# Diffusion layer on eight cores: key stage with VectorE's cosine product and splits, token transposes placed between the token sums

### What is the reference?

```python
h  = _rms(x, norm_gain) * (1 + scale) + shift          # hc likewise from ctx
k  = rope(_rms_per_64(h @ W_k) * k_norm_gain)          # context keys: no rotary
q  = rope(_rms_per_64(h @ W_q) * q_norm_gain) * dh**-0.5
w  = softmax(q1 k1^T) - lam * softmax(q2 k2^T)         # differential attention
o_a = w @ (h @ W_v)
f  = lb + (1 - lb) * sigmoid(h @ W_f)                  # forget gates, both directions
S_t = diag(f_t) S_{t-1} + outer(1 - f_t, v_t);  o_t = S_t^T q_t     # forward + backward
ya = _rms(o_a) * (1 - lam_init) * silu(h @ W_zA)
yh = _rms(o_h) * silu(h @ W_zH)
y  = (sigmoid(h @ W_gA) * (ya @ w_ba) + sigmoid(h @ W_gH) * (yh @ w_bh)) @ w_o
x  = x + gate * y
```

### What was edited?

GpSimd no longer writes the lower parts of the gate weights `gA` and `gH`, the cosine product of the keys, or the lower part of `AT`: VectorE does. The token transposes go by channel block instead of token tile: two halves of three tiles each, for block d+1 between the sums of block d, through one PSUM bank for the upper and one for the lower part. The scores have one pair of banks in place of two. The softmax weights and the sums share one buffer by head, the gate accumulators move, and the order of the weight buffers at the end changes.

```diff
@@ steps of the key stage
+    steps.append(("kT", KBLOCKS - 2))
@@ def lower_on_pool(m):
-    return what in ("gA", "gH")
+    return False
@@ buffers
-        gacc = place("gacc", [P, 4, UC], offset=HT + 40960)
+        gacc = place("gacc", [P, 4, UC], offset=HOWN)
-        wtail = [wsplit[0], wsplit_s, wsplit[1], wsplit_w, wsplit[2]]
+        wtail = [wsplit[0], wsplit[1], wsplit[2], wsplit_s, wsplit_w]
@@ TensorE
-            for i in range(2 * TILES):
-                t, part = divmod(i, 2)
-                b = 2 * (i % 3)
-                if i >= 3:
-                    pe.wait_ge(hkl_copied if (i - 3) % 2 else hkh_copied, (i - 3) // 2 + 1)
-                for k in range(KB):
-                    src = hT[:, k, part, t * P:(t + 1) * P].bitcast(F32)
-                    last = nc.tensor.transpose(two(b)[:, k * P:(k + 1) * P], src, ident)
-                last.then_inc(hk_ready, 1)
-                if i in (5, 9):
-                    key_transposes(10 + (i == 9))
+            def h_transposes(d, half):
+                n = 2 * d + half
+                for part, bank, ready, copied in ((0, 5, hkh_ready, hkh_copied), (1, 2, hkl_ready, hkl_copied)):
+                    if n > 0:
+                        pe.wait_ge(copied, n)
+                    elif part:
+                        pe.wait_ge(kblk_copied, KBLOCKS)
+                    else:
+                        pe.wait_ge(intra_used, LEVELS + 1)
+                    for t in range(3):
+                        tile = slice((3 * half + t) * P, (3 * half + t + 1) * P)
+                        last = nc.tensor.transpose(ps[bank][:, t * P:(t + 1) * P], hT[:, d, part, tile].bitcast(F32),
+                                                   ident)
+                    last.then_inc(ready, 1)
+            def scan_sums(d, half):
+                pe.wait_ge(hkh_copied, 2 * d + half + 1)
+                pe.wait_ge(hkl_copied, 2 * d + half + 1)
+                for t in range(3 * half, 3 * half + 3):
+                    if d == 0 and t % 2 == 0:
+                        pe.wait_ge(ATl_ready, t // 2 + 1)
+                    token_sums(d, d, t, ATh[:, t, :], ATl[:, t, :])
             def scores(h):
-                b = 2 + 2 * (h % 2)
-                if h >= 2:
-                    pe.wait_ge(exp_ready, h - 1)
+                if h > 0:
+                    pe.wait_ge(exp_ready, h)
...
+                mm(ps[3], qbd[:, h, :], kT[:, h, 0:512], start=True, stop=True)
...
+            h_transposes(0, 0)
+            h_transposes(0, 1)
+            key_transposes(KBLOCKS - 1)
             for d in range(KB):
-                if d > 0:
-                    scores(d)
+                scores(d)
...
-                token_sums(d, d, ATh, ATl)
+                for half in range(2):
+                    if d + 1 < KB:
+                        h_transposes(d + 1, half)
+                    scan_sums(d, half)
                 if d > 0:
                     weights_T(d - 1)
@@ ScalarE
-                if j == 1:
-                    act.wait_ge(plain_used, len(PLAIN))
-                elif 0 <= j < len(wtail):
-                    act.wait_ge(sum_ready, KB + {0: 3, 2: 6}.get(j, KB))
+                if 0 <= j < len(wtail):
+                    act.wait_ge(sum_ready, KB + {0: 3, 1: 6}.get(j, KB))
...
             for d in range(KB):
                 softmax_exp(d)
+                if d + 1 < KB:
+                    hkh_copy(2 * d + 2)
+                    hkh_copy(2 * d + 3)
                 sum_copy(d)
@@ VectorE, key_norm
-                        last = v.tensor_tensor(rr[:, :, :, b_, :], uu[:, :, :, 1 - b_, :],
-                                               bc(sn[:, :, b_, :].unsqueeze(1), [P, 4, 2, 16]), ALU.mult)
+                        v.tensor_tensor(rr[:, :, :, b_, :], uu[:, :, :, 1 - b_, :],
+                                        bc(sn[:, :, b_, :].unsqueeze(1), [P, 4, 2, 16]), ALU.mult)
+                    last = v.tensor_tensor(maps(cosp[:, at]), maps(unit_k[:, at]),
+                                           bc(cosl[:, 2 * bk + t:2 * bk + t + 1, :], [P, 4, DH]), ALU.mult)
                 link(last)
-                dve.wait_ge(cos_ready, i + 1)
                 v.tensor_tensor(kn[:, s, :], cosp[:], rotp[:], ALU.add).then_inc(kn_ready, 1)
@@ VectorE, before and in the loop
+            hkl_copy(0)
+            hkl_copy(1)
+            for i in range(TILES // 2):
+                dve.wait_ge(ATh_ready, i + 1)
+                at = slice(2 * i, 2 * i + 2)
+                v.tensor_tensor(ATl[:, at, :], AT[:, at, :], ATh[:, at, :].bitcast(F32),
+                                ALU.subtract).then_inc(ATl_ready, 1)
             for d in range(KB):
                 softmax_max(d)
+                if d + 1 < KB:
+                    hkl_copy(2 * d + 2)
                 if d in gate_parts:
                     us, k = gate_parts[d]
                     gate_sums(us, range(k, k + 1))
                 softmax_coef(d)
+                if d + 1 < KB:
+                    hkl_copy(2 * d + 3)
                 if d > 0:
                     wT_lo(d - 1)
                 if d in gate_parts:
@@ GpSimd
-                    if at[0] > 0:
-                        key_cos(at[0] - 1)
...
-            key_cos(KBLOCKS - 1)
```

More of the change, by code:

```diff
@@ L222, in hybrid_layer @@
         xnT = place("xnT", [P, KB, 2, T], offset=HT)
-        wTh = place("wTh", [P, TILES, HO], F32R, offset=HT)
-        wTl = place("wTl", [P, TILES, HO], F32R, offset=HT + 12288)
-        sumH = place("sumH", [P, KB, HO], offset=HT + 24576)
-        gacc = place("gacc", [P, 4, UC], offset=HT + 40960)
+        after_h = nc.alloc_sbuf_tensor_at("after_h", [P, HEADS, HO + 2 * TILES * TOK], F32, offset=HT)
+        sums_w = nc.alloc_sbuf_tensor_at("sums_w", [P, HEADS, HO + 2 * TILES * TOK], F32R, offset=HT)
+        sumH = after_h[:, :, 0:HO]
+        wTh = sums_w[:, :, HO:HO + TILES * TOK].rearrange("p h (t q) -> p h t q", t=TILES)
+        wTl = sums_w[:, :, HO + TILES * TOK:].rearrange("p h (t q) -> p h t q", t=TILES)
+        gacc = place("gacc", [P, 4, UC], offset=HOWN)
         xo = place("xo", [P, KB, TOK], offset=HT + 45056)
@@ L326, in hybrid_layer @@
                                                          sem("rrn_ready"))
-        u_ready, cos_ready, kn_ready = sem("u_ready"), sem("cos_ready"), sem("kn_ready")
+        u_ready, kn_ready = sem("u_ready"), sem("kn_ready")
         kT_ready, kT_copied = sem("kT_ready"), sem("kT_copied")
         ATh_ready, ATl_ready = sem("ATh_ready"), sem("ATl_ready")
-        hk_ready, hkh_copied, hkl_copied = sem("hk_ready"), sem("hkh_copied"), sem("hkl_copied")
+        hkh_ready, hkl_ready = sem("hkh_ready"), sem("hkl_ready")
+        hkh_copied, hkl_copied = sem("hkh_copied"), sem("hkl_copied")
         sum_ready, sum_copied, sum_lower = sem("sum_ready"), sem("sum_copied"), sem("sum_lower")
@@ L418, in _ @@
                 if UNITS[n] == ("v", 0):
-                    sp.wait_ge(hk_ready, 2 * TILES)
+                    sp.wait_ge(hkl_ready, 2 * KB)
                     sp.dma_start(xo[:], a["x_own"]).then_inc(xo_in, 16)
@@ L674, in _ @@
                     mm(ps[5], c["rot"], qu[:], start=True, stop=True).then_inc(qrot_ready, 1)
-            pe.wait_ge(kblk_copied, KBLOCKS)
-            pe.wait_ge(intra_used, LEVELS + 1)
-            for i in range(2 * TILES):
-                t, part = divmod(i, 2)
-                b = 2 * (i % 3)
-                if i >= 3:
-                    pe.wait_ge(hkl_copied if (i - 3) % 2 else hkh_copied, (i - 3) // 2 + 1)
-                for k in range(KB):
-                    src = hT[:, k, part, t * P:(t + 1) * P].bitcast(F32)
-                    last = nc.tensor.transpose(two(b)[:, k * P:(k + 1) * P], src, ident)
-                last.then_inc(hk_ready, 1)
-                if i in (5, 9):
-                    key_transposes(10 + (i == 9))
@@ L692, in token_sums @@
-            def token_sums(d, n, wt_h, wt_l):
-                if n >= 2:
+            def h_transposes(d, half):
[12 more added lines that the diff above has]
+                    last.then_inc(ready, 1)
@@ L695, in token_sums @@
+            def token_sums(d, n, t, wt_h, wt_l):
+                if n >= 2 and t == 0:
                     pe.wait_ge(sum_copied, n - 1)
-                if n >= KB + 2:
+                if n >= KB + 2 and t == 0:
                     pe.wait_ge(sum_lower, n - KB - 1)
[L698 to L701, removed]
@@ L703, in scores @@
-            def scores(h):
-                b = 2 + 2 * (h % 2)
-                if h >= 2:
-                    pe.wait_ge(exp_ready, h - 1)
-                mm(ps[b], qbd[:, h, :], kT[:, h, 0:512], start=True, stop=True)
-                mm(ps[b + 1][:, 0:T - 512], qbd[:, h, :], kT[:, h, 512:T], start=True, stop=True).then_inc(s_ready, 1)
+                last = mm3(ps[n % 2], hk[:, d, 0, t, :], hk[:, d, 1, t, :], wt_h, wt_l, t == 0, t == TILES - 1)
+                if t == TILES - 1:
+                    last.then_inc(sum_ready, 1)
```

(72 more changed lines are left out.)

### Where does the old version spend its time?

The page is one execution under the profiler, slowest core; times in us unless marked ns, Lnnn a source line. Parts: engine busy times, 40 slices in busy tenths (PEclk is TensorE's granted clock), DMA queues, the critical chain, the costliest instruction groups (busy, mean ns, idle before and its releaser), DMA issues.

```text
span 540.3 us, 8860 instructions; the slowest of 8 cores (536.6 to 540.3 us)
## 1 busy us (share of the span) xinstructions
PE 479.1 (89%) x3224; PEld 429.6 (80%) x3224; DVE 345.2 (64%) x464; ACT 240.6 (45%) x334; POOL 143.7 (27%) x108
## 2 busy tenths in 40 slices
PE   0796389799999999999969979898999999989787
PEld 0774369698998898889969969897788898879777
DVE  1476995877668799999283554756656211395964
ACT  2667815832543554433443425236333202358553
POOL 0100410000000001535697994955000000033330
PEclk9999699999999999999997979999999999999899
DMA  7999338745364436366222050310042252567770
GB/s 222 309 280 266 93 96 232 233 140 158 118 194 136 140 118 194 118 199 192 78 74 85 1 155 3 118 39 2 0 157 84 72 176 79 157 222 244 235 233 21
DMA packets 80698, 76.61 MB, mean 142 GB/s; under 512 B 1360, under 2 KB 79632, under 8 KB 80656
## 3 DMA queue, kind: packets, MB, share of 16 engines
q1 hardware_dynamic: 80656, 76.05, 46.9%
HBM read 75.79 MB, written 0.26 MB: 141 GB/s over the span
## 4 chain that ended last, share of the span: by engine, by line
PE 63%; DVE 10%; issue 9%; DMA 6%; ACT 5%; SPq 3%; POOL 3%; DVEq 0%; ACTq 0%; POOLq 0%
PE PS L434 13%; PE PS L435 13%; PE PS L436 13%; DMA wraw_more<-w_mod 4%; PE PS L447 4%; PE PS L448 4%; SPq L414 3%; PE PS L515 3%; ACT wsplit L808 2%; DVE wsplit L1086 2%; PE PS L499 2%; PE PS L716 2%; PE PS L579 2%; PE PS L531 2%; PE PS L578 2%
## 5 line engine op out<-in xcount | busy, mean ns | idle before, releaser
L1086 DVE TENSOR_TENSOR wsplit<-wraw,wsplit 128x2048 fp32r<-128x2048 f32 (+1 forms) x49 | 96.7, 1980 | 37.0 <-ACT wsplit L808 35.9
L808 ACT ACTIVATE wsplit<-wraw 128x2048 fp32r<-128x2048 f32 (+1 forms) x58 | 97.3, 1678 | 16.6 <-DMA wraw<-w_in 9.6
L434 PE MATMUL PS<-hT,wsplit 128*128 128x512 f32 (+1 forms) x192 | 71.2, 371 | 8.5 <-DVE wsplit L1086 7.9
L1459 POOL TENSOR_TENSOR wsplit<-wraw,wsplit 128x2048 fp32r<-128x2048 f32 x9 | 42.2, 4689 | 135.3 <-ACT wsplit L808 135.3
L435 PE MATMUL PS<-hT,wsplit 128*128 128x512 f32 (+1 forms) x192 | 69.5, 362 | 0.0
L436 PE MATMUL PS<-hT,wsplit 128*128 128x512 f32 (+1 forms) x192 | 69.5, 362 | 0.0
L434 PE MATMUL PS<-wsplit,hT 128*128 128x256 f32 x192 | 57.0, 297 | 0.0
L435 PE MATMUL PS<-wsplit,hT 128*128 128x256 f32 x192 | 55.9, 291 | 0.0
L436 PE MATMUL PS<-wsplit,hT 128*128 128x256 f32 x192 | 55.7, 290 | 0.0
L447 PE MATMUL PS<-wsplit,hown 128*128 128x256 f32 x192 | 47.2, 285 | 2.9 <-DVE wsplit L1086 2.9
L434 PEld LDWEIGHTS PS<-hT,wsplit 128*128 128x128 f32 x192 | 37.3, 194 | 15.0 <-issue 9.9
(11 more groups left out here) (253 smaller groups left out, 1094.7 us busy)
## 6 DMA issues: line engine op xcount, KB each, us to landing
wraw<-w_in SPq DMA_DIRECT2D x35, 1024.0 KB, 6.4
wraw<-w_mod SPq DMA_DIRECT2D x10, 1024.0 KB, 9.6
wraw<-w_f SPq DMA_DIRECT2D x8, 512.0 KB, 5.2
wraw<-w_b SPq DMA_DIRECT2D x8, 512.0 KB, 4.2
xt<-tokens SPq DMA_DIRECT2D x3, 1024.0 KB, 12.8
wraw<-w_br_hgrn SPq DMA_DIRECT2D x3, 1024.0 KB, 6.5
wraw<-w_br_attn SPq DMA_DIRECT2D x3, 1024.0 KB, 7.3
wraw<-w_out SPq DMA_DIRECT2D x3, 1024.0 KB, 6.8
```

The lines of the kernel that those rows point to most:

```text
L434: mm(dst, xh, yh, start=first, stop=False)
L808: f(split_buffer(m)[:, 0, :, 0:w], wraw[RAW[n]][:, :, 0:w], ACT.Copy).then_inc(hi_ready, 1)
L1086: v.tensor_tensor(s[:, 1, :, 0:w], wraw[RAW[n]][:, :, 0:w], s[:, 0, :, 0:w].bitcast(F32), ALU.subtract).then_inc(lo_dve, 1)
L1459: g.tensor_tensor(s[:, 1, :, :], wraw[RAW[n]][:], s[:, 0, :, :].bitcast(F32), ALU.subtract).then_inc(lo_pool, 1)
```

### How fast was the old version?

| | |
|---|---|
| time, median of 2 runs | 552.01 us (545.02 and 559.01) |
| profiled execution, its own time | 541.81 us |
| its span | 540.3 us on the slowest of 8 cores (536.6 to 540.3) |
| busy: TensorE / VectorE / ScalarE / GpSimd | 479.1 / 345.2 / 240.6 / 143.7 us |

### What did the forecast say?

TensorE was taken to set the pace nearly everywhere, with room in the key stage. Terms of -9 + 4.5 + 1 = -3.5 us against the 545.0 us run gave 541 us; it predicted 540 us, range 528 to 552.

### Faster or slower?

Change in run time: +2.2%.

The kernel after took 555.11 us (median of 11 runs), the kernel before 543.46 us (median of 10): ratio 1.0218, 95% interval 1.019 to 1.0246. It is about 2.2% slower: a slowdown clear of the noise, with an interval that lies on both sides of 2%. The medians are of all runs, while each ratio leaves out the few in which a part of the chip was granted a lower clock. The profiled execution's own time was 555.11 us, its span 553.5 us on the slowest core (core 4), 544.7 us on the fastest.

A forecast was written before the change was run, and what follows sets the result against it.

The forecast's parts named there:

- What bounds the kernel: Whole kernel: TensorE sets the pace nearly everywhere, 53.0 us of the scan-sum stage's 53.0, with room in the key stage.
- Key stage, -9 us: Key stage, 262 to 357 us: 6 us of TensorE's waits and 3 us of clock come back, -9 us.
- 6.8 us of lost clock: Key stage, 283 to 333 us: granted clock of 0.82 to 0.89 costs about 6.8 us, 3 us of it regained.
- VectorE would have time for it: VectorE pays 2.0 us per split and 0.45 us per cosine half, but loses 18.8 us of waits; its add shrinks.
- The loop, +4 to +5 us: Scan-sum loop with its transposes: +7 us of new waits against 2.6 us to win, net +4 to +5 us.
- a new stall: Loop: after six gate sums the maximum comes late; second half of transposes waits 2 to 3 us, three times, +7 us.
- 2.6 us to be won: Between 357 and 378 us: TensorE busy 18.4 of 21.0 us, so moving 96 transposes between the sums wins only 2.6 us.
- The end, +1 us: End of the kernel: the third weight split now waits for all sums, +1 us.
- The way to the other side: Loop: all eight rounds held about 3 us, key stage gives only 6 us, near 559 us; slower by over 2%: 0.11.

### Why was the prediction wrong?

The forecast was no clear change (540 us, range 528 to 552); measured were 555.11 us against 543.46. The main cause of the slowdown is the order of two engines' queues in the new scan-sum loop. The copies that free the transposes' PSUM banks stand behind the maximum on VectorE and the exponential on ScalarE, so TensorE waits 13.8 us for them (13.3 to 13.9 on the eight cores) and then runs part of the sums at half clock. With the first copy of each round put ahead of the maximum and the exponential, and nothing else altered, the kernel took 539.66 us, 15.5 us less (14.3 us by the ratios to the kernel before in the two sets of runs).

- **What bounds the kernel: right.** TensorE was taken to set the pace, with room in the key stage alone. With only the splits and the cosine product moved, the kernel took 527.12 us (ratio 0.9703), and the time of every later stage stayed within 1 us.
- **Key stage, -9 us: right in mechanism, too small.** The term was 6 us of waits and 3 us of the 6.8 us of lost clock, the rest being left to GpSimd's joins of the scan levels. It measured -15.0 us. TensorE's busy time between 260 and 357 us was 85.73 us; in the 81 us that the same work takes after, it was 79.57. So about 6.2 us came from the clock, now 1.00, and 9.8 us from idle time (97.0 - 85.73 = 11.3 us before, 1.4 us after); these fixed windows add up to slightly more than the stage's median. The joins, left on GpSimd, held TensorE for 1.2 us in place of 5.3. With the splits alone moved, on another chip, the stage took 6.4 us less than in the kernel before; the other 8.5 us came when the cosine product was moved too.
- **VectorE would have time for it: right.** It does 6.6 us of cosine halves, as 415 ns each against the 0.45 us assumed, but its add fell from 2356 to 693 ns each.
- **The loop, +4 to +5 us: the step that failed.** It was the difference of a new stall, three times 2 to 3 us, and 2.6 us to be won. It measured +21.3 us. The chain was named rightly, with gate sums, maximum, exponential and copy in that order, and so was the count of three rounds: rounds 2, 4 and 5 take 12.6 to 12.9 us beside 8.6 us without gate sums. The wait itself was also sized rightly, at 2.8 us. The price of such a round was not: it is 4.1 us, since behind the wait the granted clock falls (0.86 over the round) and matmuls take 0.43 us in place of 0.23. The sum had put the loop's loss of clock at nothing. With six of eight terms of each gate sum left out the kernel took 545.19 us, 9.9 us less. The 2.6 us to be won did not appear: where this stage was shortest with the new loop (copies first, and the wait described below shortened), it still took 76.2 us, against 74.0 before.
- **Round 0 was missing from the sum.** Its maximum starts only at 357.55 us, when VectorE has finished the lower part of `AT`, which the change had moved there from GpSimd; then come a table load of 1283 ns, the exponential and the copy. TensorE waited 4.1 us, and the sums after it ran at half rate too. Leaving the gate sums out didn't remove that wait; putting the copies first did. How much of it the lower part of `AT` makes isn't known, as no run gave that part back to GpSimd.
- **A second wait was missed.** The change puts the transposes of the last key block but one (number 10, counted from 0) ahead of the last own product, where TensorE waits 3.2 us for VectorE to finish that block. Putting them behind the product, with the copies first, left 0.9 us of the wait and shortened the stage from 79.6 to 76.2 us in the median; against the cores whose clock had not fallen behind the wait, it was 2.8 us. So of the 21.3 us the queues' order is 15.7 (95.3 to 79.6), this wait with its clock about 3.4, and 2.2 us are left to smaller waits that no run separates. Each of these parts holds to about 1 us, since the clock differs from core to core.
- **The end, +1 us: too small.** It measured +2.4 us in the median core, 112.6 in place of 110.2, and 112.2 to 113.4 in every variant with the new buffers. One part seen in the trace is the third weight split, which now waits for all sums and runs on ScalarE ahead of the last attention sums' copy; TensorE's wait for the lower part of those sums grew from 2.1 to 3.0 us. Whether this makes all 2.4 us wasn't tried. The stages' sum is -15.0 + 21.3 + 2.4 - 0.2 = +8.5 us in the median core. The time, that of the slowest core, rose 11.7 us, and most of that difference lies in the last stage: it took 109.3 us on the slowest core of the trace before and 115.4 us on that of the trace after, with a granted clock of 0.93 and 0.87 in the projections. Why that core was granted less isn't known.
- **The way to the other side** was given as all eight rounds held 3 us, near 559 us. The time came close to it by luck, through another sum: four rounds were held and not eight, and the key stage gave 15 us and not 6. Moving the second half of the transposes behind the sums, with one score buffer and all gate sums in place, took the kernel to 540.97 us, so it isn't the score buffer that holds the rounds.

On the table load the Trainium skill agrees: "ScalarE activation tables: per-element evaluation and per-set limits", section "What a function is on this engine", puts two functions of different sets 1283 ns apart, and the trace has 1283 ns. The kernel before has the same load, but no transposes that wait for a copy behind it.

### What carries over to other kernels?

When a copy frees a buffer that the busiest engine needs soon, look where it stands in its engine's queue, and at what the instructions ahead of it wait for: here two copies in each round changed places with the instruction ahead of them and about 15 us came back. Price a wait of the busiest engine with the clock it can cost behind it, and do so for the first round by itself, where tables load, other work is still queued and nothing is filled yet. Time a change's parts alone as well: half of this one was a gain of 3% that the other half hid.

### What was not expected of the hardware?

- TensorE waits of 2.8 to 4.1 us in the loop were followed by a few us at the lower of its two clock levels (1.2 in place of 2.4 GHz): 0.43 us for a matmul of 512 columns, then 0.23 again. In the variant with the copies first, no wait in the loop was longer than 0.7 us and the clock was 1.00 from 353 to 419 us. But the same wait does not always cost the clock. The 3.2 us wait for the last key block but one was equally long on every core; behind it the clock fell on seven of eight cores in the kernel after and on four of eight in the variant with the copies first, and stayed at 1.00 on the others. These are the 4 us behind it on core 0 and on core 1 of that variant, with 1.00 and 0.50:

```profile
346.00:350.00 4.00, 3.16 (x27) 2.84 (x26) 0.59 (x2) 1.36 (x3) 0.00 (x0) 1.00 0.00 0
```

```profile
346.00:350.00 4.00, 4.00 (x19) 4.00 (x20) 1.19 (x2) 0.60 (x1) 0.00 (x0) 0.50 0.00 0
```

- GpSimd's splits slow VectorE's instructions. Between 150 and 262 us a scan over 128x64 took this in the kernel before, and in the kernel after, where GpSimd has no splits there:

```profile
L1228 DVE TENSOR_TENSOR_SCAN qcum<-gate_f 128x64 f32<-128x64 f32 x5 | 5.7, 1133 | 0.5
```

```profile
L1250 DVE TENSOR_TENSOR_SCAN qcum<-gate_f 128x64 f32<-128x64 f32 x5 | 1.5, 292 | 0.5
```

  With the splits alone moved, that scan also took 292 ns, and the add of two key tiles went from 2356 to 810 ns. The mean of 1133 ns hides what happens: in the kernel before, the same scan takes 0.29 us or, where it starts inside a split, some 4.5 us, and ends about when the split does. Two scans and the splits beside them:

```profile
235.29 4.63 POOL L1459 TENSOR_TENSOR wsplit<-wraw,wsplit 128x2048 fp32r<-128x2048 f32 x1 [6.03 <-ACT wsplit L808]
235.34 5.00 DVE L1210 TENSOR_TENSOR_SCAN cum<-keep 128x192 f32<-128x192 f32 x1
...
245.72 4.82 POOL L1459 TENSOR_TENSOR wsplit<-wraw,wsplit 128x2048 fp32r<-128x2048 f32 x1 [5.80 <-ACT wsplit L808]
246.19 4.50 DVE L1228 TENSOR_TENSOR_SCAN qcum<-gate_f 128x64 f32<-128x64 f32 x1
```

  The Trainium skill has a mechanism for this: "SBUF — State Buffer", section "SBUF: two separate sides", says that a VectorE instruction with two inputs in SBUF and a GpSimd instruction that reads SBUF exclude each other on a shared pair of ports for a whole instruction. The trace agrees: the splits read SBUF, the add and the scans have two such inputs, and the two scans shown ended just after the split beside them, 4.5 and 5.0 us long in place of 0.29 and 0.56.
